# Block five's convolution moved into block seven's projection, and four groups of transfers re-issued

### Which function is being tuned?

```python
def conformer_conv_branch(h, w_in, dw, dw_b, ln_g, ln_b, w_out):
    p = jnp.einsum('bsd,de->bse', h, w_in)            # 1024 -> 3 x 1024
    a, b, z = jnp.split(p, 3, axis=-1)
    u = a * jax.nn.sigmoid(b)
    u = causal_depthwise_conv(u, dw, width=31) + dw_b
    u = layernorm(u, ln_g, ln_b)
    u = jax.nn.silu(u) * jax.nn.silu(z)
    return jnp.einsum('bse,ed->bsd', u, w_out)

for i in range(4):                                    # x: (2, 16384, 1024) f32
    hn = rmsnorm(h, norm_g[i])
    y = conformer_conv_branch(...) if i % 2 == 0 else multiscale_pool_branch(...)
    h = h + y
return rmsnorm(h, final_g)
```

### What was edited?

`conv(g, 5)` runs after part 1 of block 7's projection, no longer after part 2, and VectorE's eviction of it moves alike. Of the eight transfers that regroup a block's `u`, four are issued by SyncE and four by ScalarE. `v` moves through DRAM in whole rows, also in tile 0, where the leading columns were left out. In the first layer of tiles 1 and 2 the stores of the old `x` are issued two steps earlier and the loads of the new `x` later. At the start, the first weight loads stand behind the first half of a `cw` build. In `ln_rows`, `v_in(g, 7)` is issued behind the first `rb` load.

```diff
+        def shuffle_u(q, g, e, groups):
+            n, w = conv_no(g), e % 2
+            if 8 * n + e >= 2:
+                q.wait_ge(m_conv, 4 * (8 * n + e - 1))
+            q.wait_ge(a_hi, 8 * n + e + 1)
+            q.wait_ge(v_u, EVICT[("a", g, e, 2)])
+            for gr in groups:
+                q.dma_start(out=uph[w][:, gr, :], in_=u_sb[U_BUF[e]][16 * gr:16 * gr + 16, :, :]).then_inc(d_uph[w], 16)
...
# tensor_program
+                            if (e, c) == (7, 1):
+                                conv(g, 5)
                             if g in (0, 2):
                                 for k, h in FOLD.get((e, c), ()):
                                     fold(j, k, h)
-                        conv(g, e - 2)
+                        if e < 7:
+                            conv(g, e - 2)
                     conv(g, 6)
...
# scalar_program
-                q.dma_start(out=vd[e].rearrange("g r s -> r g s")[:, :, a:],
-                            in_=vph[w][:, :, a:]).then_inc(d_vw[w], 16)
+                q.dma_start(out=vd[e].rearrange("g r s -> r g s"), in_=vph[w]).then_inc(d_vw[w], 16)
...
+                    for e in range(2):
+                        shuffle_u(q, g, e, range(4, 8))
                     for e in range(2, NQ):
...
                             tanh_b(g, e, c)
+                        shuffle_u(q, g, e, range(4, 8))
                         square_v(g, e - 2)
                         v_out(g, e - 2)
...
# vector_program
+                            if (e, c) == (7, 1):
+                                evict_v(g, 5)
-                        evict_v(g, e - 2)
+                        if e < 7:
+                            evict_v(g, e - 2)
...
# gpsimd_program, start
-            load_ab(0, 0)
...
+                q.memset(vph[i][:, :, 0:zs(0)], 0.0)
...
-            build(0, 0)
+            build(0, 0, [0])
+            load_ab(0, 0)
+            build(0, 0, [1])
             load_ab(0, 1)
...
# gpsimd_program, first layer of tiles 1 and 2
                             build(n, 0)
+                            store_x(q, t - 1, 0, 0)
                             build(n, 1)
                             load_ab(g, 6)
+                            store_x(q, t - 1, 0, 1)
                             load_ab(g, 7)
...
-                            if L == 0:
-                                store_x(q, t - 1, e // 2 - 1, e % 2)
+                            if L == 0 and e < 6:
+                                store_x(q, t - 1, e // 2, e % 2)
                         for e in range(NQ):
                             load_o(g, e)
-                            if L == 0 and e < 6:
-                                load_x(q, t, e // 2, e % 2)
+                            if L == 0 and e in (3, 4, 5):
+                                load_x(q, t, (e - 3) // 2, (e - 3) % 2)
+                        if L == 0:
+                            for i in range(3, 6):
+                                load_x(q, t, i // 2, i % 2)
...
# sync_program
-                q.dma_start(out=v_ch[:, e, :, a:],
-                            in_=vd[e].rearrange("g (c p) s -> (g c) p s", p=P)[:, :, a:]).then_inc(d_v[e], 16)
+                q.dma_start(out=v_ch[:, e, :, :],
+                            in_=vd[e].rearrange("g (c p) s -> (g c) p s", p=P)).then_inc(d_v[e], 16)
...
-                v_in(g, 7)
                 q.wait_ge(v_n2, 12 * n)
...
                 for c in range(3):
+                    if c == 1:
+                        v_in(g, 7)
                     q.wait_ge(d_lnw[c], 16 * (n + 1))
...
-                    shuffle_u(g, 0)
-                    shuffle_u(g, 1)
+                    shuffle_u(q, g, 0, range(4))
+                    shuffle_u(q, g, 1, range(4))
...
-                        shuffle_u(g, e)
+                        shuffle_u(q, g, e, range(4))
```

More of the change, by code:

```diff
@@ L662, in v_out @@
             def v_out(g, e):
-                n, w, a = conv_no(g), e % 2, zs(g)
+                n, w = conv_no(g), e % 2
                 q.wait_ge(v_ph, 4 * (8 * n + e) + 4)
-                q.dma_start(out=vd[e].rearrange("g r s -> r g s")[:, :, a:],
-                            in_=vph[w][:, :, a:]).then_inc(d_vw[w], 16)
+                q.dma_start(out=vd[e].rearrange("g r s -> r g s"), in_=vph[w]).then_inc(d_vw[w], 16)
             def ln_root(g):
@@ L1123, in load_band, with v_in @@
                 q.dma_start(out=band[m % 3][:], in_=band_d[n % 2, e]).then_inc(d_band[m % 3], 16)
-            def shuffle_u(g, e):
+            def v_in(g, e):
                 n, w = conv_no(g), e % 2
[L1127 to L1135, removed]
                 q.wait_ge(d_vw[w], 16 * (4 * n + e // 2 + 1))
```

### Where does the old version spend its time?

How to read it: one execution, slowest core, us unless ns; L and a number is a source line. 1 busy time by engine, 2 the same in 40 slices (tenths; PEclk the granted TensorE clock), 3 DMA queues, 4 the chain that set the end, 5 groups by cost and what they waited for, 6 DMA issues and landing times.

```text
span 2020.9 us, 35134 instructions; the slowest of 8 cores (1996.3 to 2020.9 us)
## 1 busy us (share of the span) xinstructions
PE 1928.0 (95%) x12176; PEld 1073.6 (53%) x12176; DVE 897.4 (44%) x1415; ACT 815.1 (40%) x1377; POOL 656.0 (32%) x490
## 2 busy tenths in 40 slices
PE   4998999998999999899999999999989999999997
PEld 1565445566445556444556644555654455664453
DVE  2332824542742643282352274264238135228335
ACT  4224632412645522463342364553245324236333
POOL 4562140166110069214016511006921401651100
PEclk9999999999999999899999999999999999999999
DMA  9677343458742348933235574224894324553412
GB/s 211 114 157 127 88 69 48 76 128 159 203 92 41 50 85 209 248 79 59 48 61 102 116 224 72 43 48 66 229 244 95 55 48 63 106 127 93 63 27 115
DMA packets 197465, 216.70 MB, mean 107 GB/s; under 512 B 130640, under 2 KB 142032, under 8 KB 193968
## 3 DMA queue, kind: packets, MB, share of 16 engines
q0 software_dynamic: 51888, 116.32, 30.9%
q1 hardware_dynamic: 95488, 81.19, 15.6%
q10 hardware_dynamic: 49920, 16.94, 3.4%
HBM read 238.31 MB, written 37.98 MB: 137 GB/s over the span
## 4 chain that ended last, share of the span: by engine, by line
PE 82%; DVE 6%; DMA 6%; issue 3%; ACT 2%; SPq 2%; DVEq 0%; POOL 0%; ACTq 0%; POOLq 0%
PE ps L404 21%; PE ps L523 19%; PE ps L465 17%; PE ps L479 11%; PE ps L423 6%; PE ps L392 3%; DMA rb<-lnd 2%; PE ps L502 2%; DVE tmp L873 2%; SPq L1132 2%; PE ps L440 1%; PE ps L442 1%; DMA creg<-creg 1%; DVE x L909 1%; DVE vreg L881 1%
## 5 line engine op out<-in xcount | busy, mean ns | idle before, releaser
L1010 POOL TENSOR_TENSOR cw<-band,prm_sb 128x2560 bf16<-128x2560 f32 x96 | 450.9, 4720 | 212.7 <-PE ps L423 98.2
L1001 POOL DMA_DIRECT2D wr<-w x308 | 165.6, 544 | 1051.5 <-PE ps L465 416.9
L465 PE MATMUL ps<-slot,wr 128*128 128x512 bf16 (+4 forms) x2304 | 477.3, 358 | 13.2 <-ACT slot L653 13.2
L404 PE MATMUL ps<-slot,wr 128*128 128x512 bf16 (+3 forms) x2304 | 472.3, 361 | 10.8 <-DVE slot L799 7.3
L404 PEld LDWEIGHTS ps<-slot,wr 128*128 128x128 bf16 x2304 | 224.6, 98 | 233.0 <-issue 25.1
L465 PEld LDWEIGHTS ps<-slot,wr 128*128 128x128 bf16 x2304 | 215.0, 98 | 208.2 <-issue 19.2
L890 DVE SCALAR_TENSOR_TENSOR slot<-ps,bs,slot 128x512 bf16<-128x512 f32 (+2 forms) x144 | 99.9, 694 | 353.6 <-ACT slot L653 320.9
L523 PE MATMUL ps<-vreg,wr 128*128 128x512 bf16 (+3 forms) x1152 | 235.4, 364 | 14.9 <-DVE x L909 13.1
L653 ACT ACTIVATE slot<-ps 128x512 bf16<-128x512 f32 (+4 forms) x288 | 156.5, 549 | 202.0 <-PE ps L465 201.2
L479 PE MATMUL ps<-wr,slot 128*128 128x512 bf16 x1056 | 229.9, 379 | 0.0
L826 DVE SCALAR_TENSOR_TENSOR creg<-tmp,ps 128x512 bf16<-128x512 f32 (+3 forms) x126 | 80.1, 636 | 332.1 <-ACT tmp L622 313.2
(11 more groups left out here) (63 smaller groups left out, 1348.1 us busy)
## 6 DMA issues: line engine op xcount, KB each, us to landing
wr<-w POOLq DMA_DIRECT2D x308, 256.0 KB, 5.6
creg<-creg SPq DMA_DIRECT2D x336, 45.0 KB, 3.0
wr<-wps POOLq DMA_DIRECT2D x48, 256.0 KB, 6.2
vd<-creg ACTq DMA_DIRECT2D x32, 352.0 KB, 3.8
vreg<-vd SPq DMA_DIRECT2D x32, 352.0 KB, 4.1
x<-x POOLq DMA_DIRECT2D x8, 1024.0 KB, 11.5
band<-band SPq DMA_DIRECT2D x48, 160.0 KB, 4.4
rb<-lnd SPq DMA_DIRECT2D x12, 512.0 KB, 10.3
```

What stands on the lines that cost most here:

```text
L404: mm = q.matmul(out=o[:, 0:wab(g, c)], lhsT=wr[:, w, k * 128:k * 128 + 128], rhs=hn(g, c)[:, k, lo(g, c):], start=(k == 0), stop=(k == NQ ...
L465: mm = q.matmul(out=o[:, 0:wzo(g, c)], lhsT=wr[:, w, k * 128:k * 128 + 128], rhs=hn(g, c)[:, k, zo(g, c):], start=(k == 0), stop=(k == NQ ...
L1001: q.dma_start(out=wr[:, n % NS, :], in_=piece).then_inc(d_w[n % NS], 16)
L1010: q.tensor_tensor(out=cw[2 * (e % 2) + h].rearrange("r g (c i) -> r g c i", i=P), in0=half_band.rearrange("r (g i) -> r g i", i=P).unsquee ...
```

### How fast was the old version?

| | before |
|---|---|
| median of 3 runs | 2021.07 us |
| lowest run | 2016.79 us |
| profiled execution, its own time | 2022.56 us |
| span of its slowest core (core 1); all cores | 2020.9 us; 1996.3 to 2020.9 us |
| mean granted TensorE clock, by core | 0.985 to 0.992 |
| TensorE matmul busy | 1928.0 us (95%) |
| VectorE, ScalarE, GpSimd busy | 44%, 40%, 32% |
| chain that ended last: TensorE, VectorE, DMA, issue | 82%, 6%, 6%, 3% |
| of that chain: DMA `rb<-lnd`; SyncE's queue at L1132 (the regrouping) | 2%; 2% |

### What was expected?

TensorE was taken to bound the kernel, busy 1928.0 of 2020.9 us, leaving about 93 us idle. The terms, 15 + 3 + 8 + 3 - 7 = 22 us, gave 1999 us, between 1980 and 2017.

### What happened to the run time?

Run time went down by 1.1%.

The changed kernel takes 1997.93 us (median of 4 runs, 1996.89 us the lowest) against 2020.47 us for the kernel before on the same chip: a ratio of 0.9892, with a 95% interval of 0.9873 to 0.9911, so it is about 1.1% faster. In some executions one die or both run at a lower granted clock whatever the kernel; every ratio here leaves those out, while a median can hold one or more of them.

A forecast was written before the change was run, and what follows sets the result against it.

The forecast's parts named there:

- 15 us from the convolution's wait for regrouped `u`: Block seven: convolution five ending a projection part earlier and a halved row of issues win 15 us of 17.8 us waited.
- 3 of clock: Stretches 160 to 180 and 370 to 520 us, at 0.83 and 0.98 of the clock: 3 us come back.
- 8 from `x`'s transfers: Layer norm's rows sharing DMA engines with x's stores and loads: moving those gives 6 us from 840 us, 2 in tile 2.
- 3 from the start: TensorE's 19.4 us wait for the squares of x: 1 MB of weights less ahead of x gives 3 us.
- 7 of waits that come back: Loss of about 7 us: layer norm's own chain limits next, and ScalarE takes 2.3 us of issues per block before squares.
- the slower side: ScalarE's issues before the next tanh hold TensorE's banks, x's later loads hold up the adds: 2065 us; slower, chance 0.04.
- the next limit: After an earlier convolution, the layer norm's own chain limits the kernel; part of the 7 us that come back as waits.

### Why the time came out at 1998 us, and where the prediction's sum was wrong

The main cause: two changes of the traffic on the DMA engines made the kernel faster, `x`'s stores and loads at other places and `v` in whole rows. With the first put back alone the mean over the cores' spans rose by 10.4 us, with the second by 11.4 us. The two parts that the change is named for, convolution five's new place and the issues split between SyncE and ScalarE, cost part of the gain again. With these two parts undone the kernel runs at 0.9849 of the time before (0.9817 to 0.9881), and with them alone on the kernel before, at 1.0058 (1.0039 to 1.0077); the whole change is at 0.9892 (0.9873 to 0.9911). The first rests on two executions, and its interval and the last overlap by less than a thousandth; but the cores' mean span is 1979.1 and 1979.5 us in these two, and 1988.7 to 1989.7 us in the three of the whole change. TensorE's wait in the `z` projections for ScalarE's evictions, 7.6 to 13.2 us on each core before, is gone in the whole change and with the two parts undone, and stays with them alone (7.9 us in the mean, from 10.1).

The prediction, 1999 us, held the time, but by luck: its sum, 15 us from the convolution's wait for regrouped `u`, 3 of clock, 8 from `x`'s transfers and 3 from the start, less 7 of waits that come back, reached it by errors that cancelled. The 18 us that it took from the two named parts came out as a loss of 9.2 us by the cores' mean (1988.7 us with them, 1979.5 us without), and `v`'s rows, which it did not count, won 11.4 us.

- **The step that failed: 15 us from the convolution's wait for regrouped `u`, and 3 us of clock, by an earlier convolution five and half the issues.** It held that block seven's issues start only when convolution five has ended, so that an earlier convolution five releases them. They start when both that and block seven's `u` are there, and `u` comes from the projection part that convolution five was moved in front of. So the move shortened the time that covers them: with convolution five moved and the issues all on SyncE, TensorE reached convolution seven 6.0 us after the first of them and not 7.2, and the transfers landed 10.1 us after it and not 8.5 (means, against the kernel with neither part). TensorE's wait for regrouped `u` was 30.3 us on the slowest core, against 17.8 before, and the `z` projections took 299.6 us (mean of the cores, six stages) against 276.8 us with neither part. The two parts together do take that wait away, but alone they made the kernel 0.6% slower. With neither part but with the new traffic most of the wait stayed (9.3 us in the mean over the cores, 12.8 before), and that kernel was the faster one.
- **The price of the issues on ScalarE, inside the 7 us of waits that come back, was mis-sized and put down mostly to the layer norm.** The four issues take 2.8 us (median; 2.5 to 3.5 us in nine of ten) ahead of ScalarE's squares and the next tanh. The projections of `a` and `b` took 676.3 us with the split and 661.7 us without it, 14.6 us over six stages. With convolution five back and the split kept they still took 674.2 us. It is the mechanism that the prediction named for the slower side, 1 us in most of 48 blocks; it was real, but smaller, and 10.0 of the 14.6 us fell in stages 0 and 2 (6.9 in stage 2), where the weight folds (matmuls that combine weights) use the same PSUM banks. The layer norm's chain did not become the next limit: the output projections got 8.5 us faster.
- **`v` in whole rows had no term in the sum.** With the short rows back the kernel took 2009.88 us (0.9959), 11.4 us more by the cores' mean. In 70 us around stage 0's last convolutions the short rows made 17,896 packets instead of 12,109; loads of `v` landed in 8.3 us instead of 4.4 and stores in 9.1 us instead of 5.8. The Trainium skill ("DMA: Bandwidth & Descriptors", Specifications) gives 512 B as the least transfer for line rate; the trace agrees in kind for the loads, whose rows are 336 B short and 2,816 B whole, with 15,288 packets below that size against 8,897 in this stretch. (The stores' rows stay below it, 336 B and 352 B.) These rows were in the page of the kernel before, 130,640 packets under 512 B, and are 114,256 after.
- **`x`'s transfers, 8 us in the sum, were right in mechanism and a little small.** With them back the kernel took 2008.61 us (0.9951), 10.4 us more by the cores' mean, all but a little in the first layers of tiles 1 and 2. The layer norm's rows landed in 12.0 us with them and in 6.6 us without.
- **The start, 3 us, was right:** 25.1 us to the first projection became 21.7, and 24.5 us in the kernel that lacks the reordered loads. The weights that gave way to `x` were two loads of 256 KB, issued at 1.55 us before and at 8.97 us after, so 0.5 MB and not the 1 MB of the forecast.
- **The clock:** TensorE's mean granted clock by core was 0.985 to 0.992 and is 0.992 to 0.995. The stretches that rose to 1.00 (from 160 us at 0.83, from 840 us at 0.96) are those where TensorE had sat idle and no longer does. From 160 us the clock is also 1.00 with the two named parts undone, and still 0.83 with them alone (on the slowest cores), so most of the clock that the prediction expected from them there came with the other traffic. How many of the us won are clock and how many are wait was not separated.

What stays open: undoing `x`'s transfers and `v`'s rows one by one and the gain at the start account for 10.4 + 11.4 + 3.4 = 25.2 us by the cores' mean of the profiled executions, while all that is left without convolution five and the split won 31.3 us. Half of that gap is the choice of execution: over all executions that the ratios use, the cores' mean is 2008.3 us for the kernel before on the chip of that kernel, 1979.3 without the two parts, 1989.4 with the whole change, and 2001.1 and 2000.2 with `x`'s transfers and `v`'s rows back, so 25.9 of 29.0 us are accounted for. The rest may be the later place of the last `v` load, which was not tried alone, or these parts being worth more without the split. For the load there is a hint: behind tile 0 the kernel with `x`'s transfers back and the kernel with the two named parts alone differ only in its place. The `z` projections of the first layers of tiles 1 and 2 took 48.6 and 49.6 us with the load later, and 51.7 and 51.2 us (on another chip) with it in its old place; of these 4.7 us the output projections there lose 0.9 again. `x`'s stores and loads, and the store and the load of `v`, were not tried apart. With convolution five back, the kernel with the split (0.9864) and without it (0.9849) can't be told apart by the slowest core.

### What carries over to other kernels?

A wait for a transfer is not yet a reason to issue that transfer sooner or faster: first look at what else the DMA engines carry in the same stretch, since here issuing `x`'s transfers elsewhere and sending `v` in longer rows won 31.3 us with the start, more than the wait that was attacked was worth (12.8 us, both by the cores' mean). Before work is moved ahead to release a transfer, list all that the transfer waits for; if the work moved now stands ahead of another of these, the move releases nothing and only shortens the time that hides the transfer. Issues handed to an engine that works in order cost that engine their full time at that place, so they belong where it has nothing behind them that another engine waits for.

### What did the runs show of the hardware that I had not expected?

Leaving out columns made a transfer slower: 336 KB in short rows took 8.3 us to load where 352 KB in whole rows took 4.4 us (medians of the stretch). An issue cost 627 ns on ScalarE and 593 ns on SyncE (medians), so handing half of eight over frees 2.4 us on one engine and takes 2.5 us from the other. The Trainium skill ("DMA: Bandwidth & Descriptors", Issuing engines are not separate DMA queues) says that issuing from several engines saves only the sequencer's time to initiate. The trace agrees in part: on core 1 the regrouping's median time to landing also fell, from 3.0 us before to 2.4 us with these parts alone, and that kernel still got slower.
